# A hybrid decoder step on one core: how a page of the latent cache lies in SBUF

**Profiler page.** The page is one execution under the profiler, slowest core; times in us unless marked ns, Lnnn a source line. Parts: engine busy times, 40 slices in busy tenths (PEclk is TensorE's granted clock), DMA queues, the critical chain, the costliest instruction groups (busy, mean ns, idle before and its releaser), DMA issues. The chain is left out here.

```text
span 4837.9 us, 41888 instructions
## 1 busy us (share of the span) xinstructions
PE 3807.5 (79%) x11097; PEld 1876.3 (39%) x11097; DVE 2597.3 (54%) x6451; ACT 984.6 (20%) x2629; POOL 2438.9 (50%) x2407
## 2 busy tenths in 40 slices
PE   3378787899999999877775887666888877777876
PEld 0144543444444554334322354352444333333321
DVE  1114438665666566456651264177767746656643
ACT  0012211343333343211111031011111111111111
POOL 0010000777777777676772000006766777777774
PEclk8688888999999999899887855887999898889888
DMA  9500011999999999999995000228999999999997
GB/s 344 194 6 0 35 48 55 369 395 379 398 390 374 387 389 381 361 386 370 348 403 218 5 0 21 74 70 342 401 398 397 395 409 409 409 409 409 406 409 308
DMA packets 528328, 1390.99 MB, mean 288 GB/s; under 512 B 84978, under 2 KB 195635, under 8 KB 527220
## 3 DMA queue, kind: packets, MB, share of 16 engines
q0 software_dynamic: 331776, 1208.11, 63.8%
q1 hardware_dynamic: 195940, 180.33, 11.7%
q10 hardware_dynamic: 432, 0.44, 0.0%
HBM read 1384.30 MB, written 6.09 MB: 287 GB/s over the span
## 5 line engine op out<-in xcount | busy, mean ns | idle before, releaser
L1949 PE MATMUL bank<-px_rows,px_d 128*128 128x512 f32 (+1 forms) x2304 | 1293.8, 645 | 458.3 <-DMA px_rows<-in_peer_v,px_experts 444.3
L1577 POOL DMA_INDIRECT px_rows<-in_peer_u,px_experts x1152 | 1191.4, 1034 | 691.6 <-issue 332.8
L1577 POOL DMA_INDIRECT px_rows<-in_peer_v,px_experts x1152 | 1195.9, 1038 | 472.2 <-issue 278.3
L1950 PE MATMUL bank<-px_rows,px_d 128*128 128x512 f32 (+1 forms) x2304 | 1245.7, 624 | 0.0
L1611 DVE SCALAR_TENSOR_TENSOR px_rows<-px_rows,bank 128x1024 f32<-128x1024 f32 x576 | 697.5, 1221 | 547.0 <-DMA px_rows<-in_peer_u,px_experts 529.4
L1611 DVE SCALAR_TENSOR_TENSOR px_rows<-px_rows,h 128x1024 f32<-128x1024 f32 x576 | 690.7, 1223 | 312.0 <-DMA px_rows<-in_peer_u,px_experts 305.4
L1949 PEld LDWEIGHTS bank<-px_rows,px_d 128*128 128x128 f32 (+1 forms) x2304 | 427.4, 198 | 1009.3 <-issue 922.8
L1950 PEld LDWEIGHTS bank<-px_rows,px_d 128*128 128x128 f32 (+1 forms) x2304 | 452.1, 196 | 626.5 <-issue 626.5
L1830 ACT ACTIVATE px_d<-ident,px_coef 128x128 f32<-128x128 f32 x1024 | 346.3, 392 | 853.2 <-DVE px_coef L1621 827.0
L1692 DVE TENSOR_REDUCE px_ntop<-bank 128x1 f32<-128x512 f32 (+1 forms) x72 | 46.0, 639 | 266.1 <-PE bank L1972 265.8
L1822 ACT ACTIVATE px_gelus<-px_dots 128x8 f32<-128x8 f32 x144 | 30.0, 208 | 565.3 <-DVE px_rows L1611 564.8
(11 more groups left out here) (372 smaller groups left out, 4352.7 us busy)
## 6 DMA issues: line engine op xcount, KB each, us to landing
mr_w<-in_w_mod SPq DMA_DIRECT2D x24, 2048.0 KB, 20.1
px_room<-in_cache_mla_ckv SPq DMA_DIRECT2D x256, 128.0 KB, 6.6
px_rows<-in_peer_u,px_experts POOLq DMA_INDIRECT x1152, 9.6
px_rows<-in_peer_v,px_experts POOLq DMA_INDIRECT x1152, 10.2
pk_w<-in_peer_w_q SPq DMA_DIRECT2D x32, 512.0 KB, 3.7
px_room<-in_peer_w_q SPq DMA_DIRECT2D x16, 512.0 KB, 11.6
px_kw<-in_peer_w_q SPq DMA_DIRECT2D x16, 512.0 KB, 13.6
mod_prompt<-mod_rows SPq DMA_DIRECT2D x4, 1536.0 KB, 6.2
```

Of the source, the lines that this page charges most:

```text
L1577: pool.indirect_dma_start(row_buf[n % RING][:], None, table, offset(ap=experts[:, slot:slot + 1], axis=0)).then_inc(landed[n % RING], 16)
L1949: pe.matmul(bank[0][0:m, :], d[:, 0:m], v[:, 0:512], start=first, stop=last)
L1950: pe.matmul(bank[1][0:m, :], d[:, 0:m], v[:, 512:D], start=first, stop=last).then_inc(S_vf, 1)
```

**Timings so far.**

| what | value |
|---|---|
| time of three runs | 4855.23 us median (4835.59, 4855.23, 4856.65) |
| span of the profiled execution (no other time of it is recorded) | 4837.9 us |
| TensorE matmul busy | 3807.5 us, 79% |
| VectorE busy | 2597.3 us, 54% |
| GpSimd busy | 2438.9 us, 50% |
| ScalarE busy | 984.6 us, 20% |
| DMA, all queues | 1390.99 MB, mean 288 GB/s |
| gathers: queue q0 | 331776 packets, 1208.11 MB, 63.8% of 16 engines |
| other loads: queue q1 | 195940 packets, 180.33 MB, 11.7% of 16 engines |
| pages are asked for | from 835 to 1909 us |

**Reference program.**

```python
PAGE_SIZE, MLA_KV_LORA, MLA_ROPE = 128, 256, 32
def mla_sample(...):
    past_ckv = cache_ckv[page_table].reshape(DB, -1, MLA_KV_LORA)
    past_kpe = cache_kpe[page_table].reshape(DB, -1, MLA_ROPE)
    ...
    s = (jnp.einsum('bqhl,bkl->bhqk', q_lat, keys_ckv)
         + jnp.einsum('bqhr,bkr->bhqk', q_pe, keys_kpe)).astype(jnp.float32) * MLA_SCALE
    s = jnp.where(k_pos[None, :] <= pos[:, None], s, NEG_INF)
    p = jax.nn.softmax(s, axis=-1).astype(keys_ckv.dtype)
    o_lat = jnp.einsum('bhqk,bkl->bqhl', p, keys_ckv)

def peer(...):                      # u_tab, v_tab: (16384, 1024)
    act = jax.nn.gelu(jnp.einsum('td,thkd->thk', x_b, u_tab[e_b]), approximate=False)
    return jnp.einsum('thk,thkd->td', g_b * act, v_tab[e_b])
```

**Change tried.** A page's 128 keys lay one to a partition. They lie four to a partition on 32 partitions now, consecutive keys side by side; the four pages of a group take 32 partitions each. The two parts of a key (256 latent numbers and 32 rotary ones), which shared one row of a buffer, have areas of their own in the same buffer. Column block j of a group, over its 128 partitions, holds every fourth key of all four pages, where it held page j.

```diff
@@ -1477,7 +1477,9 @@
         PARTS = DB * PC
         n_pool = a["cache_mla_ckv"].shape[1]
         room = sbuf(s, tag + "room", [P, 12032])
-        kv = [room[:, i * 1152:(i + 1) * 1152].rearrange("p (j l) -> p j l", j=GP) for i in range(KR)]
+        kv = [room[:, i * 1152:i * 1152 + GP * KL].rearrange("p (j l) -> p j l", j=GP) for i in range(KR)]
+        kp = [room[:, i * 1152 + GP * KL:(i + 1) * 1152].rearrange("p (j l) -> p j l", j=GP) for i in range(KR)]
+        PR = P // GP
         kt = room[:, 4608:6144].rearrange("p (c n) -> p c n", c=3)
         probs, probsT = room[:, 6144:6656], room[:, 6656:7168]
         part = room[:, 7168:9472].rearrange("p (g l) -> p g l", g=PC)
@@ -1543,8 +1545,10 @@
                     sp.wait_ge(S_pps, part_of_page(m - KR) + 1)
                 for j in range(GP):
                     page = sp.value_load(pages[0:1, m * GP + j:m * GP + j + 1], min_val=0, max_val=n_pool - 1)
-                    sp.dma_start(kv[slot][:, j, 0:KL], a["cache_mla_ckv"][0, bass.ds(page, 1)].rearrange("a p l -> p (a l)")).then_inc(kv_in[slot], 16)
-                    sp.dma_start(kv[slot][:, j, KL:KL + ROPE], a["cache_mla_kpe"][0, bass.ds(page, 1)].rearrange("a p l -> p (a l)")).then_inc(kv_in[slot], 16)
+                    sp.dma_start(kv[slot][j * PR:(j + 1) * PR].rearrange("p k l -> p (k l)"),
+                                 a["cache_mla_ckv"][0, bass.ds(page, 1)].rearrange("a (p k) l -> p (a k l)", k=GP)).then_inc(kv_in[slot], 16)
+                    sp.dma_start(kp[slot][j * PR:(j + 1) * PR].rearrange("p k l -> p (k l)"),
+                                 a["cache_mla_kpe"][0, bass.ds(page, 1)].rearrange("a (p k) l -> p (a k l)", k=GP)).then_inc(kv_in[slot], 16)
             sp.wait_ge(S_ex, NTP)
             sp.wait_ge(S_pps, PARTS)
             for dst, ls, at in ((gate0_s, 0, 2 * D), (shift_s, 1, 0), (ms, 1, D)):
@@ -1954,12 +1958,12 @@
                 b, g = divmod(n, PC)
                 if i == 0 and n < PARTS and g < NG:
                     m = b * NG + g
-                    page = kv[m % KR]
+                    page, page_kpe = kv[m % KR], kp[m % KR]
                     pe.wait_ge(kv_in[m % KR], (m // KR + 1) * 2 * GP * 16)
                     for j in range(GP):
                         for c in range(2):
                             pe.transpose(bank[2 + c][:, j * P:(j + 1) * P], page[:, j, c * P:(c + 1) * P], ident[:])
-                        last = pe.transpose(bank[4][0:ROPE, j * P:(j + 1) * P], page[:, j, KL:KL + ROPE], ident[:])
+                        last = pe.transpose(bank[4][0:ROPE, j * P:(j + 1) * P], page_kpe[:, j, :], ident[:])
                     last.then_inc(S_ktps, 1)
                 if i == 1 and n < PARTS:
                     if g < NG:
@@ -1978,7 +1982,7 @@
                     if g < NG:
                         page = kv[(b * NG + g) % KR]
                         for j in range(GP):
-                            last = pe.matmul(bank[7][:, 0:KL], probsT[:, j * P:(j + 1) * P], page[:, j, 0:KL], start=(j == 0), stop=(j == GP - 1))
+                            last = pe.matmul(bank[7][:, 0:KL], probsT[:, j * P:(j + 1) * P], page[:, j, :], start=(j == 0), stop=(j == GP - 1))
                     else:
                         last = pe.matmul(bank[7][:, 0:KL], probsT[0:NS, 0:P], ckv[:], start=True, stop=True)
                     last.then_inc(S_pps, 1)
```

**Estimate beforehand.** The prediction took DMA and TensorE as both almost full while pages are read, with TensorE's idle time capping the gain at 30 us; two thirds recovered gave 4855 - 20 = 4835 us, between 4812 and 4860 in 8 of 10 cases.

**After the run.** Change in run time: +1.6%.

The changed kernel took 4922.88 us (median of 4 runs, 4912.05 to 4934.53), the kernel before 4850.62 us beside it (4835.59 to 4856.65). The ratio is 1.0159, 95% interval [1.0135, 1.0183]: slower by 1.6%; the medians lie 72 us apart.

A forecast was written before the change was run, and what follows sets the result against it.

The forecast's parts named there:

- Both DMA and TensorE are close to full while pages are read: Page reading: DMA at 386 GB/s, TensorE busy for 837 of 860 us, side by side.
- large packets cost DMA less: Page loads: per page, 32 packets of 4 KB and 32 of 512 bytes replace 128 of 1 KB and 128 of 128 bytes.
- the strongest way to the other side: Page writes to 32 adjacent partitions hold up engines carrying gathers: 125 us at full price, about 4886 us at a quarter; slower 0.08.
- The sum that gave 4835 us: Whole kernel: 4855 us less 20 us gained while pages come in, kept but not growing afterwards.
- 59 us if DMA alone set the pace: Page reading: at 408 GB/s, 852 us replace 900; about 59 us over the 1110 us in which pages come in.
- capped the gain at TensorE's idle time: Page reading: TensorE is idle for 2.7%, so at most 30 us of 1110 can be gained.
- took two thirds: Page reading: two thirds of TensorE's idle time recovered, about 20 us; the rest is ScalarE waits and tile changes.

**Why the prediction was wrong: the place of a page's writes slowed the gathers too, and TensorE hid the gain.**

The main cause first. A page laid on 32 neighbouring partitions lies in one half of them (0 to 63 or 64 to 127), and pages placed so slow not only themselves but the expert gathers that run beside it on the same DMA engines. The same kernel with each page on every fourth partition, all else equal, took 4838.5 us against 4922.9 us, ratios of 0.9989 and 1.0159 to the kernel before.

**What was foreseen and was right.** Both DMA and TensorE are close to full while pages are read; large packets cost DMA less; and 32 neighbouring partitions could turn the result round, which the prediction named as the strongest way to the other side, at a chance of 0.08. Fewer packets did save: spread over all partitions, they took 45.0 us of one engine's time for each MB of pages, against 54.7 in the kernel before.

**The step that failed: what crowded writes cost.** The sum that gave 4835 us holds nothing for the place of the writes. Only the rival did, and it sized it by the pages' own queue: that queue's share (11.4% of the engines' time) would double, for about 125 us at full price, 31 us at a quarter. The share didn't grow; it was 11.3%. From 1000 to 1900 us of the changed kernel the pages took 58.6 us of engine time for each MB where spread pages take 45.0, for 27.75 MB, which is (58.6 - 45.0) x 27.75 / 16 = 24 us of the stretch. The gathers took 44.4 where they took 41.2, for 295.67 MB, which is 3.2 x 295.67 / 16 = 59 us. So seven tenths of the cost sat in a queue that the change didn't touch. These 83 us in 900 pushed DMA's need past TensorE's; the attention stage went from 1098.8 us (1099.0 with spread pages) to 1180.6 us. Scaled to that stage they are 109 us, and 82 show: the rest went where DMA had room (an estimate). Seen by single packets, a gather's 4 KB packet that starts within 0.3 us of a page's takes 213.8 ns on average, any other 164.0; with spread pages it is 168.1 and 167.1. The pages' own packets slow down within one page: a page has 32 of 4 KB, mostly sent in one burst, and in such bursts the first 16 take 176 ns on average and the last 16 253, where spread pages have 171 and 166.

**Not neighbours, not their number, but the half.** On every second partition of one half, the kernel took 4922.7 us, as slow as on neighbours. On all 64 partitions of a half, with two keys each, 4929.6 us; on every second of all 128, with the same packets, 4837.2 us. With packets as small as in the kernel before but on 32 neighbours, 4938.3 us. The two halves are alike: with only the pages of the lower half loaded the kernel took 4846.5 us, with only those of the upper 4845.9 us. The Trainium skill (SBUF — State Buffer, Door 1: The DMA port swizzle) has a rule that would account for this: partitions 0 to 31 reach 8 of the 16 ports on DMA's side, 0 to 63 the same 8, and 64 to 127 the other 8. It gives 189 GB/s for 0 to 31, 196 GB/s for 0 to 63 and 328 GB/s for all, each for 1 MiB. The runs agree in what is slow and what isn't; the port of a single write is in no trace here. It also says (DMA: Bandwidth & Descriptors, Back-pressure in remote DMA), of transfers between cores, that "Stalled writes stall the source SDMA engine's other queues too". The slower gathers here, 44.4 against 41.2 us for each MB, look like the same thing on one core, but that a stalled write holds them was inferred, not seen.

**The gain was over-sized as well.** The prediction expected 59 us if DMA alone set the pace, from the whole gap between 386 and 408 GB/s. Large packets on all partitions saved the engines (54.7 - 45.0) x 30.02 / 16 = 18 us in 900, some 22 in the stage. It then capped the gain at TensorE's idle time, 2.7% of 1110 us, and took two thirds, 20 us. (The stage is 1098.8 us long, and pages are asked for over 1074 of them; that changes the cap by 1 us.) Spread pages of large packets gained 0.1%, about 5 us. With nearly all page loads left out the kernel still took 4831.9 us, a ratio of 0.9979, so 0.2% was about all there was to have: TensorE's idle time in the stage fell only from 35 to 23 us, so that two thirds of it were not the pages' doing. With three quarters of the weighted sums' matmuls over cached pages left out, spread large packets beat the old layout by 0.3% (0.9953 against 0.9983), so the saving on the DMA engines is real and TensorE hides most of it.

**Why the way up costs more than the way down gains.** With nearly all pages left out, and some 120 us of the engines' stretch with them (an estimate: 35.4 MB x 54.7 / 16), the stage became only 15 us shorter. With the pages crowded it became 82 us longer, and then a lighter TensorE gave nothing that can be told (4918.0 us against 4922.9). Two resources near full hide each other's costs up to the point where they cross: below it a saving on one mostly vanishes, past it a cost shows. With only half of each later group's pages loaded, all crowded, the kernel was as fast as the kernel before (1.0006), though the gathers' packets beside them were as slow (214.0 ns); but there the pages left out relieved the engines by some 50 us, so that says little about where the crossing lies. TensorE's clock was lower too: after 7.83 us without rows a pair of its matmuls took 2.04 us in place of 1.02, at a granted clock of 0.50, and the stage's 3412 matmuls kept it busy for 1092.7 us in place of 1063.6. That this lengthened the kernel beyond what DMA's pace did is not shown.

**Turns between the halves.** Asking for pages of the two halves in turn gave nothing (4916.2 us, ratio 1.0161, against 1.0159 for the changed kernel). The packet records of that run show that there was little to share: 86% of the pages' 4 KB packets lie in bursts of one page, each over in 1.05 us (median), and the next begins 1.8 us (median) after that one began. Two pages are mostly not in flight together, so each is crowded by itself.

**What stays open.** The place is shown as the cause by kernels that differ in it alone. What goes on between the DMA engines and the partitions is not: no record names the port of a write or the engine that carried it, and why a gather's packet waits beside a crowded page's was inferred.

The best kernels of the study are a page on every fourth partition with four keys each (4838.5 us, 0.9989 [0.9981, 0.9998]) and on every second with two (4837.2 us, 0.9989 [0.9979, 0.9999]). Either beats both kernels, the one before by 0.1%.

**What to carry to other kernels.**

When a load is packed into fewer and larger packets, check which partitions they land on: use a partition stride, so that every transfer still spans both 0 to 63 and 64 to 127. Price a change to one DMA queue by what it does to the others on the same engines: the engines' time for each MB of an untouched queue, before and after, shows it, as long as the engines are kept full (with nearly no page loads it was 43.3 us without any crowding, since some records held waiting). Where two engines are both near full, measure how much the one to be relieved is worth, by leaving its work out, before refining its layout.

**What the runs showed of the hardware that was not expected.**

- Page loads that stay within one half of the partitions raise the engines' time for each MB of other transfers beside them from 41.2 to 44.4 us (4 KB packets beside a page's: 213.8 ns against 164.0), and the total rate falls from about 410 GB/s to 247 to 356 GB/s for some 7 us behind each group of four pages.
- Taking turns between the halves from one transfer to the next does not help (1.0161 against 1.0159): a page's 4 KB packets go by in a burst of 1.05 us, mostly before the next page's begin.
- A page's issue with a partition stride of four takes the sync engine longer: 0.48 us against 0.32 for neighbouring partitions. The row of the kernel with spread pages (start, us, engine, line) shows it; the kernel with it was no slower for that (ratio 0.9989).

```profile
1400.37 0.48 SPq L1548 DMA_DIRECT2D px_room<-in_cache_mla_ckv  x1
```
